# First two blocks behind each inner norm taken from un-normed scaled tiles, with root and shift applied at their eviction

### What does this kernel compute?

```python
h = x
c_act = silu(c)
for i in range(2):                       # layer 0: even mixer, layer 1: odd mixer
    mod = c_act @ ada_w[i] + ada_b[i]
    sh_m, sc_m, gt_m, sh_f, sc_f, gt_f = split(mod, 6)
    hn = rms_norm(h, norm_mix_w[i]) * (1 + sc_m) + sh_m
    y = even_mixer(hn) if i == 0 else odd_mixer(hn)   # both begin with hn @ w_in
    h = h + gt_m * y
    hn = rms_norm(h, norm_ffn_w[i]) * (1 + sc_f) + sh_f
    gate, up = split(hn @ ffn_w_in[i], 2)
    h = h + gt_f * ((silu(gate) * up) @ ffn_w_out[i])
out = rms_norm(h, final_norm_w)
# rms_norm(x, w) = x * rsqrt(mean(x*x, -1) + 1e-6) * w
```

### Which lines change?

At each inner norm the kernel makes eight tiles of h times the per-feature scale, without root and shift, as high and low halves (`scaled`, `scaled_lo_of`). `first_pair` multiplies them with the first slot of the weights. The square sums stand inside its loop, as two float32 matmuls of 128x512 that leave the sum on every partition; ScalarE and VectorE then take the root and its reciprocal at 128x512 (`rb`). `shift_products` computes the shift times the weights on VectorE, and TensorE sums it in two matmuls of one column each. `first_normed` evicts the two blocks: times `rb`, and later plus the shift term. The normed tiles are made as before and feed the second pair through `as_tiles_come`. For n=1 the scaled tiles have room of their own; for n=2 and n=3 they lie in `hn_hi` and `hn_lo`, and each normed tile waits until the first pair has used the scaled one. The square sums stand behind tile 0 for n=1 and n=2, and behind tile 3 for n=3. The gate's modulation work in layer 0 moves one step later, the last two head slices of the attention's output weights share one slot, the slot parity of what follows them changes, and some semaphores are merged.

```diff
+        gs_hi, gs_lo = at("gs_hi", 116, [P, KT, T], F32R), at("gs_lo", 162, [P, KT, T], F32R)
...
         assert base + cursor[0] * KB <= nc.sbuf_usable_end, cursor
+        rb = diag[:, :, :].rearrange("p c i -> p (c i)")
+        shift_acc = rb[:, 0:256]
+        scaled_hi, scaled_lo = (None, gs_hi, hn_hi, hn_hi), (None, gs_lo, hn_lo, hn_lo)
...
                             last.then_inc(block_done, 1)
-                    if between is not None and k < KT - 1:
-                        between(k)
-
-            def norm(n, mods=()):
-
+
+            def halves(w_):
+                return w_[:, :].rearrange("p (k two m) -> p k two m", k=KT, two=2)
+
+            def first_pair(slot, unit, n, pair, mods=(), sums_at=0):
+
+                slot_ready(slot)
+                for two in range(2):
+                    pe.wait_ge(block_free, unit + two - 3)
+                mh, ml = halves(whi[slot % 2]), halves(wlo[slot % 2])
                 last_sq = sq_two[1] if n == 3 else sq
-                pe.wait_ge(sq_added, 8 * n + 7)
-                pe.matmul(bank[6][:, 0:TT], ones[:, :], bd_lower[:, 15:15 + 16 * TT:16], start=True, stop=False)
-                for c_ in range(TT):
-                    pe.matmul(bank[6][:, c_:c_ + 1], sq_sum[:, c_ * P:(c_ + 1) * P],
-                              ones[:, 0:1], start=False, stop=False)
-                pe.wait_ge(sq_done, 8 * n)
-                for c_ in range(TT):
-                    last = pe.matmul(bank[6][:, c_:c_ + 1], last_sq[:, c_ * P:(c_ + 1) * P],
-                                     ones[:, 0:1], start=False, stop=c_ == TT - 1)
-                last.then_inc(ss_done, 1)
-                for part in mods:
-                    for k in range(KT):
-                        last = mod_column(4, part, k, ada1_acc[:, (part % 3) * D:(part % 3 + 1) * D])
-                    last.then_inc(mod_sum, 1)
-                for c_ in range(TT):
-                    pe.wait_ge(diag_done, 4 * n + c_ - 2)
-                    last = pe.matmul(bank[6][:, c_ * P:(c_ + 1) * P], ones[:, :], diag[:, c_, :], start=True, stop=True)
-                last.then_inc(rb_done, 1)
+                pe.wait_ge(shift_done, n)
+                for two in range(2):
+                    pe.matmul(bank[4][:, two:two + 1], shift_acc[:, two * P:(two + 1) * P], ones[:, 0:1],
+                              start=True, stop=True)
+                for k in range(KT):
+                    pe.wait_ge(sc_done, 8 * (n - 1) + k + 1)
+                    for two in range(2):
+                        last = pass3(bank[pair[two]][:, :], mh[:, k, two, :], ml[:, k, two, :],
+                                     scaled_hi[n][:, k, :], scaled_lo[n][:, k, :], k == 0, k == KT - 1)
+                        if k == KT - 1:
+                            last.then_inc(block_done, 1)
+                        elif two == 1:
+                            last.then_inc(sc_used, 1)
+                    if k == sums_at:
+                        pe.wait_ge(sq_added, 8 * n + 7)
+                        pe.matmul(bank[6], ones[:, :], sq_sum[:, :], start=True, stop=False)
+                        pe.wait_ge(sq_done, 8 * n)
+                        pe.matmul(bank[6], ones[:, :], last_sq[:, :], start=False, stop=True).then_inc(ss_done, 1)
+                    if k == sums_at + 1:
+                        for part in mods:
+                            for m in range(KT):
+                                last = mod_column(4, part, m, ada1_acc[:, (part % 3) * D:(part % 3 + 1) * D])
+                            last.then_inc(mod_sum, 1)
 
             def mod_parts(part, accs, n_used, b=7):
 
...
                             last.then_inc(block_done, 1)
 
                     if half == 0:
-                        as_tiles_come(slot, unit, n, (0, 1),
-                                      lambda w_: w_[:, :].rearrange("p (k two m) -> p k two m", k=KT, two=2))
-                        hidden_blocks(0, 1)
+                        first_pair(slot, unit, n, (0, 1), sums_at=3 * layer)
+                        as_tiles_come(slot + 1, unit + 2, n, (2, 3), halves)
                         if layer == 0:
-                            hidden_blocks(1, 0, gate_part)
-                            hidden_blocks(1, 1)
-                        with pe.Fori(2 - layer, n_f // 2) as i:
+                            for s in range(2):
+                                hidden_blocks(1, s)
+                            hidden_blocks(2, 0)
+                            hidden_blocks(2, 1, gate_part)
+                        with pe.Fori(3 - 2 * layer, n_f // 2) as i:
                             for s in range(2):
                                 hidden_blocks(i, s)
                     else:
...

...
+            first_pair(54, B_SB, 2, PROJECT_BANKS[0:2], (9,))
+            as_tiles_come(55, B_SB, 2, PROJECT_BANKS[2:4], halves, free=(0, 0))
+            for m in range(4, 6):
                 project(0, m)
...
                 act.wait_ge(ss_done, n + 1)
-                act.activation(rstd[:, :], bank[6][:, 0:TT], ACT.Sqrt, bias=EPS_C, scale=1.0 / D)\
-                   .then_inc(sd_done, 1)
+                act.activation(rb, bank[6], ACT.Sqrt, bias=EPS_C, scale=1.0 / D).then_inc(sd_done, 1)
+
+            def scaled(n, m):
+
+                if m == 0:
+                    act.wait_ge(ns_done, n + 1)
+                act.activation(scaled_hi[n][:, m, :], h[:, m, :], ACT.Copy, scale=n_scale[:, m:m + 1])\
+                   .then_inc(sc_hi_done, 1)
...
 
-            def norm_hi(n, shift, tiles=range(KT)):
-                for k in tiles:
+            def norm_hi(n, shift, unit):
+                for k in range(KT):
+                    if k < KT - 1:
+                        act.wait_ge(sc_used, 7 * (n - 1) + k + 1)
+                    else:
+                        act.wait_ge(block_done, unit + 2)
                     act.wait_ge(h_scaled, 8 * n + k + 1)
...
+            def norm(n, shift, slot, unit):
                 hi_half(slot, 0)
                 norm_root(n)
                 hi_half(slot, 1).then_inc(hi_done, 1)
-                norm_hi(n, shift)
+                norm_hi(n, shift, unit)
 
             def square(value, n, m, i=None):
...
+                    scaled(n, m)
                     if m % 2 and m < KT - 1:
                         hi(slot + 2 + m // 2, (m // 2) % 2)
 
             residual_blocks(B_OUT0, 12, 1)
...
+                    def hidden_tiles(i, first=False):
                         for s in range(2):
                             m = hidden + 2 * i + s
-                            act.wait_ge(block_done, unit + 4 * i + 2 * s + 1)
-                            act.activation(tmp[0][:, :], bank[2 * s], ACT.Silu).then_inc(gate_act, 1)
-                            hi_at(slot + 2 + s, i, 2, s)
+                            if first and s == 0:
+                                act.wait_ge(pair_normed, 2 * n - 1)
+                                act.activation(tmp[0][:, :], tmp[0][:, :], ACT.Silu, bias=shift_bias[:, 0:1])\
+                                   .then_inc(gate_act, 1)
+                            else:
+                                act.wait_ge(block_done, unit + 4 * i + 2 * s + 1)
+                                act.activation(tmp[0][:, :], bank[2 * s], ACT.Silu).then_inc(gate_act, 1)
+                            hi_at(slot + 2 + s, i, 2, (slot + s) % 2)
...
                 TTO(wlo[s][:, 0:width], raw[s][:, 0:width], whi[s][:, 0:width].bitcast(F32), SUB)\
                     .then_inc(lo_done, 1)
 
-            def norm(n, scale_w, shift, slot):
+            def norm_scale(n, scale_w, shift):
 
                 dve.wait_ge(mod_done, (1, 3, 5, 6)[n])
-                step(STT(n_scale[:, :], mod[:, shift + 8:shift + 16], 1.0, vb[:, scale_w:scale_w + 8],
-                         ADD, MUL))
+                STT(n_scale[:, :], mod[:, shift + 8:shift + 16], 1.0, vb[:, scale_w:scale_w + 8],
+                    ADD, MUL).then_inc(ns_done, 1)
+
+            def scaled_lo_of(n, m):
+
+                dve.wait_ge(sc_hi_done, 8 * (n - 1) + m + 1)
+                STT(scaled_lo[n][:, m, :], h[:, m, :], n_scale[:, m:m + 1], scaled_hi[n][:, m, :].bitcast(F32),
+                    MUL, SUB).then_inc(sc_done, 1)
+
+            def shift_products(n, shift, slot):
+
+                dve.wait_ge(raw_in[slot % 2], 32 * (slot // 2 + 1))
+                w_ = raw[slot % 2][:, :].rearrange("p (k m) -> p k m", k=KT)
+                step(TS(shift_acc, w_[:, 0, :], mod[:, shift:shift + 1], None, MUL))
+                for k in range(1, KT):
+                    last = STT(shift_acc, w_[:, k, :], mod[:, shift + k:shift + k + 1], shift_acc, MUL, ADD)
+                    if k < KT - 1:
+                        step(last)
+                last.then_inc(shift_done, 1)
+
+            def first_normed(unit, banks_of, scale):
+
+                dve.wait_ge(block_done, unit + 2)
+                step(TS(shift_bias[:, :], bank[4][:, 0:2], scale, None, MUL))
```

(138 more changed lines are left out.)

148 lines of the change are left out of this document (78 added, 70 removed).

### What did one profiled run look like?

One profiled execution on the slowest core, in us unless ns is written; L12 is line 12 of the kernel. 1 busy time (PEld: TensorE's weight loads), 2 busy tenths in 40 slices (PEclk: granted clock), 3 DMA queues, 4 the chain that ended last, 5 costly groups with the idle time before them and its releaser, 6 DMA issues.

```text
span 1373.9 us, 18750 instructions
## 1 busy us (share of the span) xinstructions
PE 1314.5 (96%) x7439; PEld 1094.6 (80%) x7439; DVE 727.4 (53%) x838; ACT 508.1 (37%) x596; POOL 138.4 (10%) x226
## 2 busy tenths in 40 slices
PE   5899999899899999999999999999999999999997
PEld 3578888888778888888877888887778888888886
DVE  3889767466766642346645365455563333333353
ACT  7344642343322221132323375575432231222232
POOL 4207986000000000000000000000000000000000
PEclk9999999999999999999998999999999999999999
DMA  9484643406267743437423211211233323433122
GB/s 339 132 139 142 187 128 84 104 1 215 62 201 243 228 155 91 123 112 252 152 83 106 93 62 62 85 46 54 80 96 100 92 69 92 116 107 105 58 81 76
DMA packets 201545, 163.24 MB, mean 119 GB/s; under 512 B 25421, under 2 KB 191530, under 8 KB 199434
## 3 DMA queue, kind: packets, MB, share of 16 engines
q1 hardware_dynamic: 198256, 136.24, 34.2%
q0 software_dynamic: 2720, 25.99, 5.4%
q10 hardware_dynamic: 506, 0.12, 0.0%
HBM read 157.21 MB, written 4.19 MB: 117 GB/s over the span
## 4 chain that ended last, share of the span: by engine, by line
PE 87%; DVE 7%; ACT 3%; issue 2%; DMA 0%; ACTq 0%; DVEq 0%
PE banks L489 25%; PE banks L490 24%; PE banks L491 24%; PE banks L785 2%; PE banks L1148 1%; PE banks L1110 1%; PE banks L495 1%; PE banks L587 1%; PE banks L775 1%; PE banks L833 1%; DVE wlo L1779 1%; PE banks L707 0%; DVE tmp L1884 0%; PE banks L596 0%; DVE hn_lo L1888 0%
## 5 line engine op out<-in xcount | busy, mean ns | idle before, releaser
L489 PE MATMUL banks<-hn_hi,whi 128*128 128x512 f32 x992 | 394.0, 397 | 13.0 <-DVE hn_lo L1801 7.4
L490 PE MATMUL banks<-hn_lo,whi 128*128 128x512 f32 x992 | 390.1, 393 | 0.0
L491 PE MATMUL banks<-hn_hi,wlo 128*128 128x512 f32 x992 | 389.8, 393 | 0.0
L1779 DVE TENSOR_TENSOR wlo<-raw,whi 128x2048 fp32r<-128x2048 f32 (+3 forms) x110 | 234.0, 2130 | 124.0 <-ACT whi L1332 60.0
L1332 ACT ACTIVATE whi<-raw 128x2048 fp32r<-128x2048 f32 (+1 forms) x66 | 123.1, 1866 | 314.9 <-PE banks L491 314.8
L489 PEld LDWEIGHTS banks<-hn_hi,whi 128*128 128x128 f32 x992 | 188.8, 190 | 53.9 <-issue 11.7
L491 PEld LDWEIGHTS banks<-hn_hi,wlo 128*128 128x128 f32 x992 | 188.7, 190 | 39.9
L490 PEld LDWEIGHTS banks<-hn_lo,whi 128*128 128x128 f32 x992 | 188.9, 190 | 38.2
L489 PE MATMUL banks<-ff_hi,whi 128*128 128x512 f32 x416 | 165.7, 398 | 2.4 <-DVE ada_acc L2197 1.6
L491 PE MATMUL banks<-ff_hi,wlo 128*128 128x512 f32 x416 | 162.2, 390 | 0.0
L490 PE MATMUL banks<-ff_lo,whi 128*128 128x512 f32 x416 | 162.1, 390 | 0.0
(11 more groups left out here) (471 smaller groups left out, 1634.0 us busy)
## 6 DMA issues: line engine op xcount, KB each, us to landing
raw<-in_ffn_w_in_dram SPq DMA_DIRECT2D x88, 512.0 KB, 4.9
ada_in<-in_ada_w_dram POOLq DMA_DIRECT2D x16, 1536.0 KB, 6.3
ada_in<-in_ada_w_dram SPq DMA_DIRECT2D x24, 512.0 KB, 4.3
raw<-in_ffn_w_out_dram SPq DMA_DIRECT2D x32, 384.0 KB, 3.7
raw<-in_sb_w_in_dram SPq DMA_DIRECT2D x24, 512.0 KB, 4.1
raw<-in_hy_w_in_dram SPq DMA_DIRECT2D x20, 512.0 KB, 6.0
raw<-in_ffn_w_out_dram SPq DMA_DIRECT2D x32, 320.0 KB, 3.4
ada_first<-in_ada_w_dram SPq DMA_DIRECT2D x8, 1024.0 KB, 14.3
```

The costliest lines, as they stand in the source:

```text
L489: pe.matmul(o, lh, rh, start=first, stop=False)
L490: pe.matmul(o, lh, rl, start=False, stop=False)
L491: return pe.matmul(o, ll, rh, start=False, stop=last)
L1779: TTO(wlo[s][:, 0:width], raw[s][:, 0:width], whi[s][:, 0:width].bitcast(F32), SUB)\
```

### How long did it take before?

| | us |
|---|---|
| three runs | 1371.25 (1370.87 to 1375.25) |
| profiled execution, span | 1373.9 |
| TensorE busy (share of span) | 1314.5 (96%) |
| VectorE busy | 727.4 (53%) |
| ScalarE busy | 508.1 (37%) |
| ScalarE rounding of one 128x2048 slot, mean (L1332) | 1.87 |
| VectorE subtraction at 128x512 for the low half of one tile, mean (L1801) | 0.75 |

### Faster or slower?

New time over old: 1.0052, so slower.

The changed kernel takes 1379.58 us (median of 7 runs, 1377.44 to 1383.11) where the kernel before takes 1371.96 us (7 runs, 1370.58 to 1375.60). The ratio is 1.0052, with a 95% interval of 1.0038 to 1.0066. It is slower by 0.5%, 7.6 us by the medians and 7.1 us by the ratio. The profiled execution has a span of 1381.3 us, against 1373.9 us before.

What follows compares the result with a forecast made beforehand. The prediction took TensorE to bound the kernel (1314.5 of 1373.9 us busy). Removed gaps of 32 us, less 7.5 for added matmuls and 9 for waits, gave about 15.5 us gained: 1355.5 us, range 1348 to 1364.

Steps and rivals of the forecast that it cites:

- The old gaps are worth 32 us: At the three norms: TensorE gaps of 27.4 us plus slow clock behind them, about 34 us, of which about 32 removable.
- TensorE should not wait in the first pair, as the last tile has 9 us of matmuls ahead of it: First pair at each norm: other scaled tiles are ready beforehand, the last has some 9 us of matmuls ahead; no wait.
- Plain float32 matmuls and shift columns, 7.5 us: Added TensorE work: two float32 matmuls, 2.1 us per norm, about 2.5 with shift columns, 7.5 us in all.
- The reciprocal takes 3.4 us: VectorE, behind the first pair's sums: reciprocal at 512 elements per partition, estimated at 3.4 us from smaller sizes.
- Second and third pair wait 9 us in all: TensorE waits about 3 us at n=3, and the third pair another 2 to 3 us at each norm; together about 9.
- the sentence on the slower outcome: VectorE's longer queue delays several weight slots and the clock falls in each wait: 1376 us; chance of slower 0.02.
- The clock returns to full speed and stays there: TensorE at the norms: half-clock loss, some 2.1 us per norm, counted within the removable time; no new loss subtracted.
- 12 us more per norm would give 1376 us: Slower end: late weight slots from VectorE's queue and repeated clock falls add 12 us per norm, giving 1376 us.

### Why was the prediction wrong?

The forecast was 15.5 us faster (1355.5 us), and the kernel became about 7.6 us slower (1379.58 against 1371.96 us). There are three inner norms: n=1 between mixer and feed-forward of layer 0, n=2 between the layers, n=3 in layer 1. The main cause is that much of the path at each norm moved onto VectorE, which got some 12 us more work per norm (net) in an in-order queue: the products of the shift with the weights (4.0 us), eight low halves of the scaled tiles (6.0 us), and a reciprocal over 128x512 (3.35 us, where 0.18 us for 128x4 and 0.88 us for spreading did before). With seven of the eight shift products left out the kernel took 1370.6 us, with the reciprocal replaced by a cheap operation 1368.6 us, and with both 1360.2 us, 0.83% faster than the kernel before (0.6 to 1.1%). That is 19.4 us less than the changed kernel for 19.6 us of VectorE work left out. That the two numbers are so near is in part luck: in the trace TensorE's waits fell by 11.7 us and its loss to half clock by 10.4 us.

- **The old gaps are worth 32 us.** The prediction took the idle time ahead of the first normed matmul and the slow clock behind it as removed. The old gaps did go: the first pair no longer waits for the root. But new waits of 21.7 us and 12.1 us of half clock, 33.8 us, came in their place. With VectorE's work shortened by 6.5 us per norm the idea paid 11 to 13 us (1360.2 against 1373.1 us for the kernel before in the same set of runs).
- **TensorE should not wait in the first pair, as the last tile has 9 us of matmuls ahead of it.** This step failed. The first pair's matmuls did have their tiles, but the square sums stand in TensorE's program behind tile 0, and the last squares were 3.5 us late at n=1. At n=2 the pair waited 2.3 us for its own first slot, and at n=3 2.1 us for a residual; with 0.4 us more at n=1 this is 8.3 us where the prediction had none. In all three cases VectorE was still working through its queue. At n=1 the last residual started 5.5 us after TensorE had finished its block, behind 4.0 us of shift products, a weight slot's low half and gate work. The prediction looked at when TensorE would need the data and not at what had been put in front of the last residual on VectorE. It had named this queue only in the sentence on the slower outcome.
- **Plain float32 matmuls and shift columns, 7.5 us.** Nearly right: at full clock the two sums take 0.86 us each and the shift columns 0.36 us, 2.1 us per norm or 6.2 us in all. As the change also drops the small matmuls that summed and spread before, TensorE's work at full clock came out 1.6 us less than before.
- **The reciprocal takes 3.4 us.** Right: 3354 ns. The Trainium skill, page "VectorE: DVE Perf Modes", section "First, the fixed hardware budget", says that the reciprocal runs as an iterative divide with a repeat count of 8. The traces agree that it is a long operation, and do not show the count: 3354 ns is 7.9 times the 427 ns of a multiply and add on the same tile, and 4.9 times the 0.69 us of an operation on two such tiles.
- **Second and third pair wait 9 us in all.** The mechanism was right, the size too small: 0.3, 3.7, 3.2, 4.8 and 1.4 us, 13.4 us. Part of it is TensorE's own order: ahead of the reciprocal VectorE was idle for 5.1 us at n=2 and 4.2 us at n=3, as TensorE reached the square sums late, at half clock behind its wait at n=2 and behind four tiles at n=3. Moving the sums at n=2 three tiles back moved the second slot's low half and the third pair by the same 3.9 us, so the chain has no slack there. No run moved the sums at n=3 forward.
- **The clock returns to full speed and stays there.** This was assumed without being said, outside the sentence on the slower outcome, and failed. TensorE worked 24.2 us at half the granted clock behind six waits, which cost 12.1 us; before, three such stretches held 19.05 us and cost 9.5 us. The Trainium skill, page "TensorE: Matmul & The Clock Gate", section "HAM oscillation — how this bites in real kernels", says that a kernel that idles TensorE again and again pays the slow restart each time. The traces agree: one stretch at a granted clock of 0.5, the 1.2 GHz level, per norm became two. The two were shorter, so that the clock was at half for 27.3 us in either kernel, now with more work in it.
- **12 us more per norm would give 1376 us.** This sum for the slower outcome was wrong: 1376 is 20.5 us above the forecast, about 7 us per norm, and 12 us per norm would be 1391.5 us. The kernel lost 24 us against the forecast, 8 us per norm. The way named there, a late VectorE queue and a clock that falls again, is what happened, and it had been given a chance of 0.02.

With the measured sizes the sum nearly closes: 32 gained, less 6.2 for the added matmuls, 21.7 for waits and 12.1 for the clock, is 8.0 us slower. The medians have 7.6 us, and the two traces differ by 8.5 us from the first norm on. It is good to a few us only, as the 32 were an estimate and a wait of 1.4 us for the gate work behind n=1 went away as well.

What stays open: a kernel with the square sums at n=1 three tiles further back took 1375.6 us, 4.0 us less than the changed one. Its trace is 3.6 us shorter from the first norm on, and gives 0.7 us of this to the chain and about 2.5 us to fewer and shorter half-clock stretches, one of them at a norm that was not edited, and why that one was shorter no run shows. The change also moved the gate's modulation work, the sharing of one weight slot and the slots' parity. No run took these apart.

### What carries over to other kernels?

Work that is taken off the bottleneck's wait has to be done somewhere: before moving it, write down the in-order queue of the engine that gets it, and see which operation the bottleneck needs next and what now stands in front of that. A long stall cut into two short ones is not half the price if the clock falls behind each. Where a statistic must come late, a column operation on 4 elements that is spread by TensorE can be cheaper for the path than the same one on the spread tile: from the start of the reciprocal to the first scaled tile it was 1.75 us at n=1 in the kernel before (0.18 us and 0.88 us of it on VectorE) and 3.4 us in the changed one. No run tried the old form in the changed kernel.

### What did the runs show of the hardware?

- The same wait does not always end in the same clock (shares of the granted clock, 1.00 being the 2.4 GHz level and 0.50 the 1.2 GHz level). A wait of 2.1 us at n=3 was followed by 3.6 us at a granted clock of 0.53 in the changed kernel, and by 8.0 us at 1.00 in the kernel with one shift term. Behind the same wait of 2.3 us at n=2 the half-clock stretch took about 6.8 us in the changed kernel and 3.4 us in the ones with late sums at n=1 and without the reciprocal.
- The clock can fall after work has begun again: at n=2 in the changed kernel TensorE resumed at 778.99 us and was at half clock from about 780.4 to 783.8 us.
- Ahead of the first inner norm, with the same instructions, the end of the last block lay between 354.06 and 357.43 us in the profiled executions of the changed kernel and its variants (358.57 us before), with the granted clock falling in different places between 20 and 300 us. A difference of 3 us between two profiled spans of such kernels can therefore lie ahead of what was changed, and stages have to be compared.
